# A hybrid decoder trunk: earlier requests for convolution weights, unread products around the last down blocks, and RWKV filling work moved behind each level's doubling products

## The diff under test

Requests for convolution chunks 0, 1 and 2 go between the small parameters, and chunk 3 follows them. One unread product is dropped after the expert ranking, and two are added ahead of each of the last two down blocks of a layer. In the levels TensorE's filling work goes behind the XT/TX products; ScalarE takes tokens and keys a level or more later and computes the second decay after the last level's copies; VectorE makes the scaled rows `ar` of the next pair (step 3 of `prepare`) after the last level, and those of w = 1 after `take_bar` and `set_pairs` of w = 0. VectorE's wait for the bonus sums ahead of `take_level(pair, 0, w)` stays where it was, and so does GpSimd's order.

```diff
@@ -331,6 +331,13 @@
             small(rows[40:48, 1, :], row(a["rwkv_ln_w"][0]), "rows_loaded")
             small(rows[48:56, 1, :], row(a["rwkv_ln_b"][0]), "rows_loaded")
             small(wdt, a["e_w_in"][0].rearrange("(p k) c -> p k c", k=KD)[:, :, DT_COL:RWKV_COL])
+            small(dt_bias[:], a["ssd_dt_bias"][0].partition_broadcast(P))
+            small(a_log[:], a["ssd_a_log"][0].partition_broadcast(P))
+
+            def conv_chunk(s):
+                sp.wait_ge(S("projected"), 2 * s + 2)
+                chunk(s, (Z_CHUNKS + s) * COLS)
+            conv_chunk(0)
             for l in range(2):
                 small(router_w[:, l, :, 0:GROUPS], a["moe_w_coarse"][l].rearrange("(p k) e -> p k e", k=KD))
                 for g in range(GROUPS):
@@ -338,8 +345,7 @@
                           a["moe_w_fine"][l, g].rearrange("(p k) e -> p k e", k=KD))
                 small(router_b[:, l, 0:GROUPS], a["moe_b_coarse"][l].partition_broadcast(P))
                 small(router_b[:, l, GROUPS:], a["moe_b_fine"][l].rearrange("g e -> (g e)").partition_broadcast(P))
-            small(dt_bias[:], a["ssd_dt_bias"][0].partition_broadcast(P))
-            small(a_log[:], a["ssd_a_log"][0].partition_broadcast(P))
+                conv_chunk(l + 1)
             small(sinks[:], a["attn_sinks"][0].partition_broadcast(P))
             for half in range(2):
                 small(d_skip[64 * half:64 * half + 64, :],
@@ -352,10 +358,10 @@
             assert n == PARAM_LOADS, n
 
 
-            with sp.Fori(0, CONV_CHUNKS // RING) as i:
-                for s in range(RING):
-                    sp.wait_ge(S("projected"), 2 * (i * RING + s) + 2)
-                    chunk(s, (i * RING + Z_CHUNKS + s) * COLS)
+            conv_chunk(RING - 1)
+            for s in range(RING):
+                sp.wait_ge(S("projected"), 2 * (RING + s) + 2)
+                chunk(s, (RING + Z_CHUNKS + s) * COLS)
 
             sp.wait_ge(S("projected"), 2 * CONV_CHUNKS + 2)
             chunk(0, (RWKV_CHUNKS - 1) * COLS + RWKV_COL)
@@ -907,13 +913,30 @@
                         if n == 0:
                             pe.wait_ge(S("x_level"), pair * 22 + w + 1)
                         else:
-                            pe.wait_ge(S("x_level"), pair * 22 + 2 + 4 * (n - 1) + 2 * w + (2 if n < 4 else 1))
+                            pe.wait_ge(S("x_level"), pair * 22 + 2 + 4 * (n - 1) + 2 * w + 2)
                         for m in range(4):
                             c, hh = m // 2, m % 2
                             for q, other in (halfs, halfs[::-1]):
                                 i = pe.matmul(ps[other, 4 * w + 1, m * HD:(m + 1) * HD], lower[q, hh, c, 0, q],
                                               X[w][q, m, :], start=True, stop=True, skip_group_check=True)
                         i.then_inc(S("lx"), 1)
+                    for w in range(2):
+                        xt = XT[2 * (pair % 2) + w]
+                        pe.wait_ge(S("lx_taken"), pair * 12 + 2 * n + w + 1)
+                        if n:
+                            pe.wait_ge(S("x_level"), pair * 22 + 2 + 4 * (n - 1) + 2 * w + 2)
+                        elif pair:
+                            pe.wait_ge(S("solved"), 2 * (pair - 1) + w + 1)
+                        if n == 4:
+                            pe.wait_ge(S("kar_raw"), 2 * pair + 1)
+                        for m in range(4):
+                            for q, other in (halfs, halfs[::-1]):
+                                pe.matmul(ps[q, 4 * w + 2, m * HD:(m + 1) * HD], xt[other, m, :], TX[w][other, m, :],
+                                          start=True, stop=True, skip_group_check=True)
+                                i = pe.matmul(ps[other, 4 * w + (n < 4), (4 + m) * HD:(5 + m) * HD],
+                                              TX[w][other, m, :], xt[other, m, :], start=True, stop=True,
+                                              skip_group_check=True)
+                        i.then_inc(S("xlx"), 1)
                     if n == 0:
                         bonus_sums()
                         tokens(pair, 0)
@@ -922,23 +945,6 @@
                         kar_scores(pair, 0)
                     elif n == 2:
                         kar_scores(pair, 1)
-                    for w in range(2):
-                        xt = XT[2 * (pair % 2) + w]
-                        pe.wait_ge(S("lx_taken"), pair * 12 + 2 * n + w + 1)
-                        if n:
-                            pe.wait_ge(S("x_level"), pair * 22 + 2 + 4 * (n - 1) + 2 * w + 2)
-                        elif pair:
-                            pe.wait_ge(S("solved"), 2 * (pair - 1) + w + 1)
-                        if n == 3:
-                            pe.wait_ge(S("kar_raw"), 2 * pair + 1)
-                        for m in range(4):
-                            for q, other in (halfs, halfs[::-1]):
-                                pe.matmul(ps[q, 4 * w + 2, m * HD:(m + 1) * HD], xt[other, m, :], TX[w][other, m, :],
-                                          start=True, stop=True, skip_group_check=True)
-                                i = pe.matmul(ps[other, 4 * w + (n < 3), (4 + m) * HD:(5 + m) * HD],
-                                              TX[w][other, m, :], xt[other, m, :], start=True, stop=True,
-                                              skip_group_check=True)
-                        i.then_inc(S("xlx"), 1)
 
             def last_level(pair):
 
@@ -1102,7 +1108,7 @@
                 for t in range(NT):
                     i = pe.matmul(ps[:, 2, 0:EXPERTS], ones[:], both[:, t, :], start=(t == 0), stop=(t == 1))
                 i.then_inc(S("ranked"), 1)
-                idle_products(2, 3)
+                idle_products(1, 3)
 
                 pe.wait_ge(S("hf_ready"), l + 1)
                 pe.wait_ge(S(f"sel_ready_l{l}"), 1)
@@ -1190,6 +1196,8 @@
                         return
                     for j in range(4):
                         place, loaded, count = block(2, j)
+                        if j > 1:
+                            idle_products(2, 4)
                         pe.wait_ge(loaded, count)
                         for half in range(2):
                             for q in range(STRIPS):
@@ -1446,24 +1454,24 @@
                                        ps[:, 4 * w + 1, 0:4 * HD].rearrange("p (m b r t) -> p m b r t", m=4, r=2,
                                                                             t=2 << n)[:, :, :, 0],
                                        ACT.Copy).then_inc(S("lx_taken"), 1)
-                    if n == 0:
+                    if n == 1:
                         take_tokens(pair, 0)
-                    elif n == 1:
+                    elif n == 2:
                         take_tokens(pair, 1)
-                        take_keys(pair, 0, 0)
-                    elif n == 2:
-                        take_keys(pair, 0, 1)
                         if more:
                             decays(2 * pair + 2)
                     elif n == 3:
+                        take_keys(pair, 0, 0)
+                        take_keys(pair, 0, 1)
+                    elif n == 4:
                         take_keys(pair, 1, 0)
                         take_keys(pair, 1, 1)
-                    elif more:
-                        decays(2 * pair + 3)
                 for w in range(2):
                     act.wait_ge(S("lx"), pair * 12 + 10 + w + 1)
                     act.activation(TX[w][0:HD].rearrange("p m t -> p (m t)"), ps[0:HD, 4 * w + 1, 0:4 * HD],
                                    ACT.Copy).then_inc(S("lx_taken"), 1)
+                if more:
+                    decays(2 * pair + 3)
                 for w in range(2):
                     act.wait_ge(S("xe_out"), 2 * pair + w + 1)
                     act.activation(XE[w][0:HD].rearrange("p m t -> p (m t)"), ps[0:HD, 4 * w + 2, 0:4 * HD],
@@ -1863,7 +1871,7 @@
                         dst.rearrange("p m (b r t) -> p m b r t", r=2, t=2 << n)[:, :, :, side, :],
                         bc(half_blocks(halves[:, 5 * side + n, :], n, side).bitcast(I32).unsqueeze(1), 4, blocks,
                            2 << n),
-                        ps[:, 4 * w + (2 if side == 0 else n < 3), side * 4 * HD:(side + 1) * 4 * HD].rearrange(
+                        ps[:, 4 * w + (2 if side == 0 else n < 4), side * 4 * HD:(side + 1) * 4 * HD].rearrange(
                             "p (m b r t) -> p m b r t", m=4, r=2, t=2 << n)[:, :, :, side]
                         ).then_inc(S("x_level"), 1)
 
@@ -1871,9 +1879,9 @@
 
                 more = pair < KD // 2 - 1
                 if more:
-                    prepare(2 * pair + 3, 3)
                     take_bar(pair + 1, 0)
                     set_pairs(pair + 1, 0)
+                    prepare(2 * pair + 3, 3)
                 for w in range(2):
                     dve.wait_ge(S("rhs_out"), 4 * pair + w + 1)
```

(2 more changed lines are left out.)

## The program it belongs to

```python
h = x
hn = rms_norm(h, ln_mix[0]); proj = hn @ e_w_in[0]            # z | xbc | dt | RWKV columns
xbc = silu(causal_depthwise_conv(xbc, conv_w, conv_b))
y_ssd = ssd_mixer(z, xbc, dt, ...)
def step(s, inp):                                              # RWKV-7, 16 heads of 64, 256 tokens
    r_t, w_t, k_t, v_t, a_t, b_t = inp
    sa = jnp.einsum("bhvk,bhk->bhv", s, a_t)
    s = s * w_t + sa[..., None] * b_t + v_t[..., None] * k_t
    return s, jnp.einsum("bhvk,bhk->bhv", s, r_t)
h = h + concatenate([y_ssd, y_rwkv]) @ e_w_out[0]
h = h + hier_moe(rms_norm(h, ln_ffn[0]), ...)                  # top-1 group of 4, top-2 of its 8 experts
h = h + swa_sink_attention(rms_norm(h, ln_mix[1]) @ o_w_in[0], ...) @ o_w_out[0]
h = h + hier_moe(rms_norm(h, ln_ffn[1]), ...)
def run_block(tok, e):
    return (silu(x[tok] @ w_gate[e]) * (x[tok] @ w_up[e])) @ w_down[e]
```

## The kernel as it stood

| what | before |
|---|---|
| median of 3 runs | 1506.45 us |
| profiled execution | 1504.25 us, span 1502.5 us |
| TensorE busy | 74% of the span |
| chain that ended last | PE 46%, DMA 43%, SPq 4%, DVE 4% |
| 0 to 413 us | input projection, SSM and RWKV |
| 413 to 907 us and 1016 to 1498 us | output projections and the two expert stages |
| one RWKV pair | first LX at 291.46, next pair's at 321.18 us |
| GpSimd's four copies of XA and XE in that pair | 308.00 to 310.09 us |
| VectorE's `take_bar` and `set_pairs` for w = 0 | 310.04 + 1.34 us, 311.47 + 1.28 us |

### One profiled run, no edit

How to read it: one execution, slowest core, us unless ns; L and a number is a source line. 1 busy time by engine, 2 the same in 40 slices (tenths; PEclk the granted TensorE clock), 3 DMA queues, 4 the chain that set the end, 5 groups by cost and what they waited for, 6 DMA issues and landing times.

```text
span 1502.5 us, 19974 instructions
## 1 busy us (share of the span) xinstructions
PE 1109.5 (74%) x8584; PEld 633.9 (42%) x8584; DVE 372.7 (25%) x975; ACT 204.1 (14%) x473; POOL 65.4 (4%) x186
## 2 busy tenths in 40 slices
PE   7799997999997557566565568899665655656666
PEld 6687886888553122122121226665221212212211
DVE  1254678674313010010100101243301001001001
ACT  2024112343121000000000002253000000000000
POOL 6000002232000000000000000000000000000000
PEclk9999998999999788777787789999877877877878
DMA  6642321001298999999999999412999999999996
GB/s 154 196 140 85 112 85 56 3 4 58 113 373 363 428 428 427 428 427 428 427 427 428 427 404 344 176 49 112 408 428 427 427 429 427 427 429 427 427 426 266
DMA packets 88212, 452.79 MB, mean 301 GB/s; under 512 B 18317, under 2 KB 50231, under 8 KB 66615
## 3 DMA queue, kind: packets, MB, share of 16 engines
q1 hardware_dynamic: 88119, 451.44, 74.1%
HBM read 450.37 MB, written 1.05 MB: 300 GB/s over the span
## 4 chain that ended last, share of the span: by engine, by line
PE 46%; DMA 43%; SPq 4%; DVE 4%; issue 1%; DVEq 1%; ACT 1%; ACTq 0%
DMA arena<-in_moe_w_gate 16%; DMA arena<-in_moe_w_down 15%; DMA arena<-in_moe_w_up 11%; PE ps L1153 9%; PE ps L663 7%; PE ps L711 5%; PE ps L1187 4%; PE ps L834 4%; PE ps L1164 2%; PE ps L824 2%; SPq L321 2%; SPq L398 1%; PE ps L914 1%; DMA arena<-in_e_w_in 1%; SPq L402 1%
## 5 line engine op out<-in xcount | busy, mean ns | idle before, releaser
L1153 PE MATMUL ps<-arena 128*32 128x512 f32 x1792 | 255.4, 734 | 240.4 <-DMA arena<-in_moe_w_gate 145.0
L1153 PEld LDWEIGHTS ps<-arena 128*32 128x32 f32 x1792 | 70.2, 132 | 424.4 <-issue 424.4
L1187 PE MATMUL ps<-arena 128*32 128x512 f32 x896 | 130.1, 746 | 88.6 <-DMA arena<-in_moe_w_down 88.6
L2104 DVE TENSOR_TENSOR arena<-arena,ps 128x512 f32<-128x512 f32 x16 | 11.0, 688 | 509.3 <-PE ps L1153 500.1
L663 PE MATMUL ps<-arena 128*128 128x256 f32 x576 | 129.8, 388 | 9.8 <-DMA arena<-in_e_w_in 7.8
L663 PEld LDWEIGHTS ps<-arena 128*128 128x128 f32 x576 | 111.5, 195 | 26.8 <-DMA arena<-in_e_w_in 8.2
L1187 PEld LDWEIGHTS ps<-arena 128*32 128x32 f32 x896 | 35.7, 134 | 173.6 <-issue 173.6
L711 PE MATMUL ps<-arena 128*128 128x256 f32 x416 | 94.8, 385 | 0.7 <-ACT arena L1392 0.7
L711 PEld LDWEIGHTS ps<-arena 128*128 128x128 f32 x416 | 79.7, 193 | 14.3 <-issue 2.4
L2109 DVE COPY arena<-ps 128x512 f32<-128x512 f32 x16 | 11.1, 692 | 249.2 <-PE ps L1187 220.3
L1076 PEld LDWEIGHTS ps<-arena 128*128 128x128 f32 x512 | 58.4, 192 | 14.1 <-issue 14.1
(11 more groups left out here) (356 smaller groups left out, 1211.7 us busy)
## 6 DMA issues: line engine op xcount, KB each, us to landing
arena<-in_moe_w_gate SPq DMA_DIRECT2D x64, 2048.0 KB, 21.6
arena<-in_moe_w_up SPq DMA_DIRECT2D x64, 2048.0 KB, 20.4
arena<-in_moe_w_down SPq DMA_DIRECT2D x64, 2048.0 KB, 20.3
arena<-in_e_w_in SPq DMA_DIRECT2D x25, 1024.0 KB, 5.5
arena<-in_e_w_out SPq DMA_DIRECT2D x4, 2048.0 KB, 7.9
arena<-in_o_w_in SPq DMA_DIRECT2D x6, 1024.0 KB, 13.7
arena<-in_o_w_out SPq DMA_DIRECT2D x2, 2048.0 KB, 10.1
h<-in_x SPq DMA_DIRECT2D x2, 512.0 KB, 4.1
```

The source lines that it names most:

```text
L1153: strips_together(kind, block, lambda q, k, half, w, start, stop: pe.matmul(ps[32 * q:32 * q + 32, 4 + kind, :], xg[:, k, q * SLOTS:(q + 1 ...
L1187: strips_together(2, block, lambda q, k, half, w, start, stop: pe.matmul(ps[32 * q:32 * q + 32, 6 + half, :], hidT[:, k, q * SLOTS:(q + 1) ...
```

## Expected

Up to the experts the chain of waits was taken to run almost wholly on TensorE, with expert stages bound by DMA. 1506.5 - 9.6 + 10 - 2 gave about 1505 us; likeliest 1504 us, range 1493 to 1511.

## On the chip

Run time went up by 0.67%.

| | before | after |
|---|---|---|
| median | 1507.17 us (11 runs, 1503.91 to 1520.26) | 1516.53 us (11 runs, 1512.06 to 1532.96) |
| ratio after to before | | 1.0067, 95% interval 1.0039 to 1.0094 |
| profiled execution | 1504.25 us, span 1502.5 us | 1525.15 us, span 1523.4 us |
| from the first `turn_inverse` products to the output projection (RWKV) | 258.88 to 382.70 us: 123.8 us | 247.07 to 393.00 us: 145.9 us |
| one RWKV pair, the second | 29.7 us | 36.5 us |

The kernel became slower by 0.67%, and the likeliest time given was 1504 us. The profiled execution of after lies 8.6 us above its median, so its stages are read one by one and not by their total, and a size read in it is that of one execution.

What follows compares the result with a forecast made beforehand.

Steps and rivals of the forecast that it cites:

- Early weights: At the start, TensorE's 7.82 us wait for the first convolution chunk goes, plus about 1.8 us of low-clock products: minus 9.6 us.
- RWKV: In the RWKV levels, moving filling work later hides little and delays VectorE and GpSimd: plus 10 us in sum.
- second bar scores: Late GpSimd decayed keys and VectorE scaled rows hold them back; bar-score delays cost 2.3 us in each of three pairs, 7 us.
- the bonus sums: Before level 0 VectorE waits for them, now behind the doubling products: about 0.8 us more per pair, 3.2 us in all.
- Unread products: Before the last down blocks they can keep the clock up: 1 us in each of two layers, minus 2 us.
- The other side: Strongest way to the faster side: GpSimd and VectorE keep their slack, RWKV costs nothing, 1494 us; faster by over 0.5% 0.33.

## Looking back

### Why the prediction was wrong

The forecast was 1504 us, within 0.5% of before, range 1493 to 1511; the kernel took 1516.53 us, 0.67% slower.

- **The main cause of the outcome** is the stretch of RWKV in which TensorE makes the second bar scores of the next pair. These products need two things, VectorE's scaled rows and GpSimd's decayed keys, and the change makes both late: the rows by putting them behind `take_bar` and `set_pairs` (VectorE's masked copies for the next pair), the decayed keys because ScalarE takes the raw keys from PSUM one to two levels later and GpSimd's fixed order waits for them. Putting both back, and keeping everything else of the change, gave 1499.45 us, 17.1 us less than the changed kernel's 1516.53. Putting back the rows alone gave 1518.34 us, the keys alone 1511.12 us. Undoing all of the RWKV part gave 1497.71 us. The loss shows as waits and as slow work: in the traces TensorE stood idle in RWKV for 13.8 us in place of 4.2, and the same number of products kept it busy for 132.1 us in place of 119.6, at a granted clock of 0.88 in place of 0.98.
- **Early weights, forecast at 9.6 us won: right.** Alone they gave 1494.41 us, ratio 0.9927, 11 us less than before; in its trace RWKV begins at 248.86 us in place of 258.88, 10.0 us. The mechanism is the one forecast: TensorE no longer stands still for 7.82 us behind the parameters, and the products behind that wait run at the high clock. The first chunk is now asked for at 21.23 us in place of 37.28. The Trainium skill, "DMA: Bandwidth & Descriptors", Queues, rings and completion order, says that each DMA engine consumes the descriptors of a ring in order; the chunk asked for behind all parameters took 14.96 us to land in the trace of before, where the median of this weight's loads was 5.5 us, which fits that.
- **RWKV, forecast at 10 us lost: the wrong step, too small by half.** Medians with and without that part of the change show 18.8 us; the traces show 22.1 us, but that of the changed kernel is an execution 8.6 us above its median. As a sum of waits the forecast was near: TensorE's idle time in RWKV grew by 9.6 us. The forecast had put the second bar scores behind both late inputs and given 2.3 us for each of three pairs to the bar scores, with 0.8 us more for the bonus sums, 3.1 us; up to the second bar scores the second pair lost 0.8 and 2.1 us, 2.9 us. For the bonus sums alone 3.2 us over four pairs was too much: with both inputs early and only TensorE's new order left, RWKV lost 1.5 us in all. The term it left out is the work at the low clock that came with the waits: 12.5 us in that trace. In the second pair the granted clock was 0.50, the 1.2 GHz level, for 9 us behind a wait of 2.0 us, and the rest of the pair took 12.1 us in place of 8.2, without waiting for anything: 3.9 us, more than the wait. The last pair lost 5 us at the low clock too (0.63 and 0.52 from 374 to 386 us), though it has no bar scores to wait for and its longest wait was 1.0 us. With both inputs early the clock was at 1.00 from 255 us to the end of RWKV, but for the two kernels with one input still late the profiles have 136.8 and 137.2 us of RWKV, so the size of this term changes from execution to execution or with the length of the wait; which of the two isn't shown.
- **Unread products (matmuls whose result nobody reads) at the last down blocks, forecast at 2 us won: wrong.** With early weights and them the kernel took 1497.71 us, with early weights alone 1494.41; the ratios to before, 0.993 and 0.9927, don't differ. The last block of layer 0 ran at full clock with and without them (1.92 us both times), so the 3.31 us of the trace of before, on which the forecast rested, was that execution's clock and not a fixed cost. The forecast gave no price to the product dropped ahead of the gather. In one trace without it the gather took 6.72 us, with it 3.81; in five others without it the clock had fallen before that place, so what the drop costs isn't shown. Nor is it shown where the 10.6 us went that the changed kernel's trace lost behind RWKV: the two traces without the unread part of the change have 1119.8 and 1117.8 us there, the six with it 1124.5 to 1134.8.
- **The other side.** The forecast looked for its miss on the fast side, with RWKV free of loss, and gave slower by over 0.5% one chance in ten. The profile before had shown products at a low clock behind the 7.82 us wait, and the forecast used that for the early weights, but not for the waits that its own sum added to RWKV.

What stays open, besides that: how much of RWKV's loss an average run owes to the low clock rather than to the waits. Filling the wait with unread products went with a high clock in three of four pairs of one profile, and RWKV was 10 us shorter there, yet the kernel's time, 1515.84 us, isn't separated from 1516.53, and RWKV took 136.8 us in a profile of a kernel without filling and with one input late.

### What to carry to other kernels

Before filling work is moved behind the step that it used to hide, list who consumes it and in what order: here copies taken one to two levels later moved a whole fixed queue on GpSimd, and two engines came late at the same product, so that mending one alone left a 1.6 us wait in place of 2.0. Where a wait of 1 to 2 us is added between thin products on TensorE, count the work behind it at the low clock as well. A slow stretch seen once at the low clock is no fixed cost: look whether another execution has it before counting on winning it back.

### What the runs showed of the hardware

- The clock fell around short waits. Behind 1.60 us of idle time the bar scores took 2.08 us in place of 1.14, and in one trace, with 1.26 us of idle time ahead of it in place of 0.40, the gather (32 matmul records) took 6.72 us in place of 3.81. The same code doesn't always meet it: without the dropped product the gather took from 5.10 to 6.72 us in layer 0 of six profiles, in five of which the clock fell earlier than in the sixth, and 3.81 us in layer 1 of two of them. The Trainium skill, "TensorE: Matmul & The Clock Gate", Part 1 (What's actually happening), tells that the point at which the clock changes differs from run to run; these rows agree.
- A wait of 2.97 us between down blocks left the clock high in one profile (1.92 us for 16 matmul records), and one of 3.26 us left it low in another (3.31 us).
- Unread products put into a stretch that is already slow run slow as well, and then cost more than the wait: eight of them took 2.79 us, and the wait they were to fill was 2.0 us.
